# A scan moved behind the next block's gate operands, and the last output block stored in three pieces

**Profiler page.** One profiled execution on the slowest core, in us unless ns is written; L12 is line 12 of the kernel. 1 busy time (PEld: TensorE's weight loads), 2 busy tenths in 40 slices (PEclk: granted clock), 3 DMA queues, 4 the chain that ended last, 5 costly groups with the idle time before them and its releaser, 6 DMA issues.

```text
span 824.2 us, 12511 instructions
## 1 busy us (share of the span) xinstructions
PE 815.0 (99%) x4292; PEld 704.3 (85%) x4292; DVE 507.1 (62%) x672; ACT 440.4 (53%) x655; POOL 29.1 (4%) x30
## 2 busy tenths in 40 slices
PE   8999999999999999999999999999999999999997
PEld 8887888888888888888888899999999888888885
DVE  4776666665585655665784688777776533333335
ACT  6557777776664443444243657666676632233332
POOL 1640000000000000000000000000000000000000
PEclk8999999999999999999999999999999999999999
DMA  9951433326096666676437031333333423322302
GB/s 320 348 159 33 118 109 108 107 78 182 26 271 190 201 188 178 193 204 178 128 127 231 1 103 52 103 102 102 103 109 119 155 103 102 99 82 99 102 1 102
DMA packets 132895, 109.52 MB, mean 133 GB/s; under 512 B 4460, under 2 KB 117252, under 8 KB 132868
## 3 DMA queue, kind: packets, MB, share of 16 engines
q1 hardware_dynamic: 132772, 109.12, 44.3%
q10 hardware_dynamic: 64, 0.02, 0.0%
q0 software_dynamic: 32, 0.02, 0.0%
HBM read 107.04 MB, written 2.10 MB: 132 GB/s over the span
## 4 chain that ended last, share of the span: by engine, by line
PE 94%; DVE 2%; ACT 1%; DMA 1%; issue 1%; SPq 0%; ACTq 0%; DVEq 0%
PE ps L438 31%; PE ps L439 30%; PE ps L440 30%; PE ps L1488 1%; DMA graw<-in_w_gate_i_dram 1%; PE ps L1509 0%; DMA erows<-in_b_mod_dram 0%; PE ps L1653 0%; PE ps L1496 0%; DVE sp L1075 0%; PE ps L1522 0%; DVE w_lo L1143 0%; PE ps L1625 0%; PE ps L1626 0%; PE ps L1535 0%
## 5 line engine op out<-in xcount | busy, mean ns | idle before, releaser
L438 PE MATMUL ps<-ht_hi,w_hi 128*128 128x512 f32 x448 | 175.5, 392 | 0.0
L439 PE MATMUL ps<-ht_lo,w_hi 128*128 128x512 f32 x448 | 174.7, 390 | 0.0
L440 PE MATMUL ps<-ht_hi,w_lo 128*128 128x512 f32 x448 | 174.4, 389 | 0.0
L1051 DVE TENSOR_TENSOR w_lo<-raw,w_hi 128x1024 fp32r<-128x1024 f32 x100 | 121.9, 1223 | 57.0 <-ACT w_hi L653 55.1
L653 ACT ACTIVATE w_hi<-raw 128x1024 fp32r<-128x1024 f32 x96 | 100.4, 1050 | 32.6 <-PE ps L440 30.9
L438 PEld LDWEIGHTS ps<-ht_hi,w_hi 128*128 128x128 f32 x448 | 84.3, 188 | 18.7 <-issue 1.0
L438 PE MATMUL ps<-w_hi,hd_hi 128*128 128x512 f32 x256 | 99.6, 389 | 0.0
L439 PE MATMUL ps<-w_lo,hd_hi 128*128 128x512 f32 x256 | 99.6, 389 | 0.0
L440 PE MATMUL ps<-w_hi,hd_lo 128*128 128x512 f32 x256 | 99.6, 389 | 0.0
L440 PEld LDWEIGHTS ps<-ht_hi,w_lo 128*128 128x128 f32 x448 | 84.3, 188 | 17.8
L439 PEld LDWEIGHTS ps<-ht_lo,w_hi 128*128 128x128 f32 x448 | 84.3, 188 | 17.1
(11 more groups left out here) (234 smaller groups left out, 1504.0 us busy)
## 6 DMA issues: line engine op xcount, KB each, us to landing
raw<-in_w_in_dram SPq DMA_DIRECT2D x48, 512.0 KB, 4.8
modraw<-in_w_mod_dram SPq DMA_DIRECT2D x32, 512.0 KB, 4.0
raw<-in_w_mlp_down_dram SPq DMA_DIRECT2D x32, 512.0 KB, 3.3
up_raw<-in_w_mlp_up_dram SPq DMA_DIRECT2D x56, 256.0 KB, 3.5
mod_raw<-in_w_mod_dram SPq DMA_DIRECT2D x32, 256.0 KB, 7.3
xs<-in_x_dram SPq DMA_DIRECT2D x8, 512.0 KB, 5.7
raw<-in_w_a_out_dram SPq DMA_DIRECT2D x8, 512.0 KB, 5.3
raw<-in_w_b_out_dram SPq DMA_DIRECT2D x8, 512.0 KB, 5.6
```

What stands on the lines that cost most here:

```text
L438: nc.tensor.matmul(dst, l_hi, r_hi, start=first, stop=False, skip_group_check=chained)
L439: nc.tensor.matmul(dst, l_hi, r_lo, start=False, stop=False, skip_group_check=chained)
L440: return nc.tensor.matmul(dst, l_lo, r_hi, start=False, stop=last, skip_group_check=chained)
L1051: V.tensor_tensor(w_lo[:, slot, :], raw[:, slot, :], f(w_hi[:, slot, :]), ALU.subtract).then_inc(w_lo_ready, 1)
```

**Starting point.**

| what | value |
|---|---|
| time, median of 3 runs | 826.84 us (826.39 to 827.14) |
| the profiled execution's own time | 826.06 us |
| its span in the trace | 824.2 us |
| PE (TensorE matmul) busy | 815.0 us, 99% of the span |
| DVE (VectorE) busy | 507.1 us, 62% |
| ACT (ScalarE) busy | 440.4 us, 53% |
| chain that ended last | PE 94%, DVE 2%, ACT 1%, DMA 1%, issue 1% |

**Task.**

```python
def hybrid_mixer(h, ...):
    proj = h @ w_in
    b_a, c_a, v_a, x_b, g_b, u_a, u_b = jnp.split(proj, SPLITS, axis=-1)
    y_a = b_a * causal_dwconv(c_a * v_a, conv_a_w, conv_a_b)
    x_b = causal_dwconv(x_b, conv_b_w, conv_b_b)
    y_b = rg_lru(x_b, w_gate_r, b_gate_r, w_gate_i, b_gate_i, lru_lambda) * jax.nn.gelu(g_b)
    m = jax.nn.sigmoid(u_a) * (y_a @ w_a_out) + jax.nn.sigmoid(u_b) * (y_b @ w_b_out)
    return m @ w_o

def rg_lru(x, w_r, b_r, w_i, b_i, lam):        # 8 heads of 128 channels
    r = sigmoid(block_diag_linear(x, w_r, b_r))
    i = sigmoid(block_diag_linear(x, w_i, b_i))
    log_a = -8.0 * r * softplus(-lam)
    a = exp(log_a)
    mult = sqrt(-expm1(2.0 * log_a))
    return chunked_linear_scan(a, mult * (i * x))     # h[t] = a[t] * h[t-1] + b[t]

# around it, with the adaLN shifts, scales and gates sh, sc, gt:
x = x + gt_m * rms_norm(hybrid_mixer(h, ...), g_post_mix)
h = rms_norm(x, g_pre_mlp) * (1.0 + sc_f) + sh_f
x = x + gt_f * rms_norm(jnp.square(relu(h @ w_mlp_up)) @ w_mlp_down, g_post_mlp)
```

**Modification.** In `mix(0)` and `mix(1)`, VectorE calls `after_conv()` behind the low halves of the gates' operands instead of ahead of them; for `mix(0)` it does nothing, for `mix(1)` it is the multiply and the scan of block 0. In the loop over the other blocks the order stays. The last token block's second half of 512 channels is normalized, added and stored as two pieces of 256 channels.

```diff
+        def out_pieces(t):
+            return [(0, HALF), (HALF, HALF + HALF // 2), (HALF + HALF // 2, D)] if t == TB - 1 else [(0, HALF), (HALF, D)]
+
@@ SyncE
             for t in range(TB):
-                for h in range(2):
-                    sp_eng.wait_ge(z_out, 2 * t + h + 1)
-                    sp_eng.dma_start(out_v[:, t, h * HALF:(h + 1) * HALF],
-                                     xs[:, t, h * HALF:(h + 1) * HALF]).then_inc(out_done, 16)
-            sp_eng.wait_ge(out_done, 16 * 2 * TB)
+                for i, (c0, c1) in enumerate(out_pieces(t)):
+                    sp_eng.wait_ge(z_out, 2 * t + i + 1)
+                    sp_eng.dma_start(out_v[:, t, c0:c1], xs[:, t, c0:c1]).then_inc(out_done, 16)
+            sp_eng.wait_ge(out_done, 16 * (2 * TB + 1))
@@ VectorE, mix(n, after_conv, splits)
-                after_conv()
+                if not first:
+                    after_conv()
                 dve.wait_ge(xc_hi_ready, n + 1)
                 wait(dve, gates_done, n)
                 V.tensor_tensor(xc_lo[:, :], xc[:, :], f(xc_hi[:, :]), ALU.subtract).then_inc(xc_lo_ready, 1)
                 dve.wait_ge(g_hi_ready, n + 1)
                 V.tensor_tensor(g_lo[:, :, :], graw[:, :, :], f(g_hi[:, :, :]), ALU.subtract).then_inc(g_lo_ready, 1)
+                if first:
+
+                    after_conv()
@@ VectorE, end of each token block
-                for h in range(2):
-                    cs = slice(h * HALF, (h + 1) * HALF)
-                    V.scalar_tensor_tensor(xs[:, t, cs], y2[:, cs], stat[:, t:t + 1], xs[:, t, cs],
+                for c0, c1 in out_pieces(t):
+                    V.scalar_tensor_tensor(xs[:, t, c0:c1], y2[:, c0:c1], stat[:, t:t + 1], xs[:, t, c0:c1],
                                            ALU.mult, ALU.add).then_inc(z_out, 1)
```

**Estimate beforehand.** TensorE, busy in 99% of the span, was taken to set the time. From 826.84 us, 0.7 us lost at the third block's gates and 0.0 won at the tail gave 827.5 us, range 826.5 to 828.4.

**After the run.** New time over old: 1.0015, so close to no change.

| | before | after |
|---|---|---|
| time, median | 826.19 us (22 runs, 825.07 to 827.43) | 827.45 us (22 runs, 826.58 to 828.22) |
| the profiled execution's own time | 826.06 us | 827.26 us |
| its span in the trace | 824.2 us | 825.5 us |

The ratio of the times is 1.0015, with a 95% interval of 1.0009 to 1.0022: the kernel became about 1.26 us slower. The 826.84 us ahead of the prediction was the median of three of the 22 runs of before.

The account below looks back on a forecast made before the run.

Parts of the forecast that it names:

- The wait that goes: Ahead of the second column block's gates: xc_lo starts 1.02 us earlier, so TensorE's 0.51 us wait goes.
- The gap that opens on VectorE: VectorE idles while ScalarE makes xc_hi; the second block's low halves and all behind them come 0.84 us later.
- Where TensorE would pay: At the third block's gates, beginning at about 100.6 instead of 99.89 us, as their low halves end 0.84 us later.
- The size of that loss: At the third block's gates: the 0.51 us won is spent waiting, and 0.7 us is lost on top and stays.
- The tail: Last token block's stores: three pieces move the same bytes as two, given 0.0 us, up to 0.2 us won.
- The prediction's slower case: Last 256 KB at half rate, 0.7 us, plus the gates' full 0.84 us: 828.5 us; slower had chance 0.06.
- The call of no change beyond 0.2%: Whole kernel: 827.5 us lies within 0.2% of 826.84 us; same was given chance 0.91.

**Why the prediction was nearly right, and where it was short.**

**The main cause.** The kernel became 1.26 us slower (ratio 1.0015, 1.0009 to 1.0022), chiefly because the scan, moved behind the low halves of the second block's gate operands, made all of VectorE's later work for that block 0.86 us late. With it came late ScalarE's ya_hi (the high half of the product that VectorE makes last for the block), the third block's `xc` and the third block's gates. With the scan moved alone the third block's gates started 0.86 us later than before, counted from the same operation, and the kernel took 827.55 us against 826.36. The rest in the traces is the store in three pieces: 4.11 us from the last block's first write to the end, against 3.87. In the two profiles the terms are 0.09 us of start, 0.86 of scan, 0.01 in between and 0.24 at the end, 1.20 us together, the difference of the spans (825.45 - 824.25).

**The wait that goes: right.** The prediction took TensorE's 0.51 us ahead of the second block's gates to vanish, with the low half xc_lo held by ScalarE's high half xc_hi and no longer by the scan. It did: xc_lo started 0.04 us after xc_hi ended, 1.0 us earlier than before, and TensorE's waits hold no xc_lo any more.

**The gap that opens on VectorE: right.** The prediction had VectorE idle while ScalarE makes xc_hi, a time that the multiply and the scan used to fill, and all behind it 0.84 us late. VectorE idles 0.76 us there now, its next operation, w_lo, came 0.87 us late (82.77 against 81.81, less the 0.09 us of start), and ScalarE's idle time ahead of ya_hi rose from 3.50 to 4.36 us. The chain of waits after runs just this way (start, us, what):

```profile
80.58 0.42 DVE g_lo L1193
81.00 0.61 DVE i_t L1170
...
82.77 1.20 DVE w_lo L1053
83.97 0.68 DVE ca L1210
...
85.53 0.70 DVE ca L1217
...
86.79 1.04 ACT w_hi L655
...
89.15 0.69 ACT r_t L725
...
93.63 0.58 ACT xbp L742
94.21 0.68 ACT xc L744
```

In the kernel before, the chain was TensorE's matmuls from the second block's gates on; now it is VectorE's and ScalarE's work from the second block's operands to the third block's `xc`.

**Where TensorE would pay: partly missed.** The prediction had it wait at the third block's gates. It stood first at column unit 12, the 24 matmuls ahead of those gates, for 0.97 us, because the unit's bank is free only when ScalarE's `xc` has read it; the `xc` is late by the same chain. Counted from the same operation, the unit's last matmul started 0.72 us later than before. The gates started 0.86 us later, as they wait for their last operand, g_lo, as well: in all six kernels they came 0.24 or 0.25 us behind g_lo's end, though 0.34 to 0.49 us behind the start of the unit's last matmul.

**The size of that loss: short by 0.16 us.** 0.7 was forecast, 0.86 came. The step that was mis-sized is the time from the end of g_lo, the last of the gates' low halves, to their first matmul. The prediction let the gates start 0.1 us behind their last operand. They started 0.25 us behind it in both kernels (99.64 to 99.89 before, 100.59 to 100.84 after), so the full lateness came through.

**The tail: missed.** The prediction gave the store in three pieces 0.0, with up to 0.2 us to be won, as the two stores already moved back to back. The bytes are the same, but the slices at the end ran at 325 to 343 GB/s, against 356 to 419 before. With the three pieces alone, the time from the first of the last writes to the end was 4.10 us, in the kernels with two halves 3.85 to 3.87. Behind that first write the last DMA packet ended at 3.20 us instead of 3.12, so the transfer itself makes 0.08 of the 0.24 us: its packets took 46 ns for a row of 1 KB against 84 ns for one of 2 KB, about 1.1 times as long per byte. The other 0.16 us lies behind the last packet, until the last store is reported complete. That store was also issued later, 1.63 us behind the first write against 1.44. Which of the later issue and the additional completion makes the 0.16 us was not tried.

The Trainium skill, page "DMA: Bandwidth & Descriptors", section "Why small descriptors are slow (HBM only)", has a fixed overhead of about 3 cycles for each packet, beside its beats of 32 bytes. By it rows of 1 KB instead of 2 KB would take (35/32) / (67/64) = 1.045 times as long, an estimate of some 0.03 us for 256 KB. The sign agrees here; the 0.08 us by which the last packet ended later is larger, so the page's rule is at most a part of it.

The prediction's slower case, in which the small pieces move at half the rate, adds up to 826.84 + 0.84 + 0.7 = 828.4 us and not to its 828.5; at 1.1 times as long per byte, the small pieces were far from it.

**The time.** 827.5 us was forecast and 827.45 came, but the hit is better than its terms, and that is luck. The forecast added 0.7 us, and the change cost 1.26; the forecast's base was 826.84 us, the median of three runs, and the kernel before, over 22 runs, takes 826.19. The two misses nearly cancel. The call of no change beyond 0.2% held.

**What shows the cause.** With the scan left in place and an operation that holds VectorE for 0.84 us put behind the operands, the third block's gates came 0.84 us late, just as with the scan moved. So the 0.51 us of waiting saved at one set of gates counts for nothing while a serial chain sets the next. With the scan put still later, behind the product that ya_hi waits for, TensorE waits neither for xc_lo nor for `xc`: the second block's gates came 0.89 us and the third's 0.67 us earlier than before, and the kernel took 825.82 us against 826.36 (ratio 0.9991, 0.9982 to 1.0000; the interval just reaches no change, so the gain rests on the trace).

**What to carry to other kernels.**

Ahead of taking a wait off the busiest engine, follow the helper engines from that point to the next place where the busiest engine takes their results: if nothing idles along that chain, the lateness that a moved operation causes behind the first hand-over is paid in full at the second, as the 0.86 us here. An operation that runs while its engine would wait for another anyway is free; moved elsewhere, it costs time. When an operation has to be moved out of the way, put it behind the last thing that another engine on that chain waits for, and not just behind the first.

**What was not expected of the hardware.**

- From the end of g_lo to the gates' first matmul it took 0.10 us at the second block (before: 81.89 to 81.99, and 81.43 to 81.53 with the three pieces alone), but 0.25 us at the third, which is the first round of TensorE's hardware loop: 99.64 to 99.89 before, 100.59 to 100.84 after, 98.78 to 99.03 with the scan behind the product that ya_hi waits for. All six kernels have 0.24 or 0.25 us there; that the loop is the reason was not tried.
- Cutting the last store in two, with rows of 1 KB instead of 2 KB, lengthened the tail by 0.24 us, though its bytes were the same. Only 0.08 us of it passed before the last packet ended; 0.16 us passed between that and the end.
